# Decoder trunk on one core: the narrow gate columns' weight tiles hold high and low parts side by side, and are multiplied in two passes instead of three

**Profile.** The page is one execution under the profiler, slowest core; times in us unless marked ns, Lnnn a source line. Parts: engine busy times, 40 slices in busy tenths (PEclk is TensorE's granted clock), DMA queues, the critical chain, the costliest instruction groups (busy, mean ns, idle before and its releaser), DMA issues.

```text
span 2876.2 us, 42218 instructions
## 1 busy us (share of the span) xinstructions
PE 2768.0 (96%) x16931; PEld 2495.9 (87%) x16931; DVE 1328.4 (46%) x2130; ACT 551.7 (19%) x861; POOL 885.6 (31%) x490
## 2 busy tenths in 40 slices
PE   5999989999999999999998999999999999999998
PEld 3899955557899999999998999944999999999998
DVE  4215767773463434343437114166354443544445
ACT  4200014442231100100113123144140001010100
POOL 2322245553223232323232332200232324333330
PEclk9999989999999999999999999999999999999999
DMA  8311167776313223223112123141311111111111
GB/s 318 120 42 44 47 222 241 243 256 216 103 59 106 71 89 102 67 96 110 37 52 96 45 74 110 30 149 64 111 37 45 52 36 51 36 58 41 47 44 59
DMA packets 208122, 275.34 MB, mean 96 GB/s; under 512 B 10742, under 2 KB 152713, under 8 KB 201068
## 3 DMA queue, kind: packets, MB, share of 16 engines
q1 hardware_dynamic: 204812, 255.89, 27.2%
q10 hardware_dynamic: 3024, 16.88, 1.5%
q0 software_dynamic: 144, 0.52, 0.0%
HBM read 245.24 MB, written 28.04 MB: 95 GB/s over the span
## 4 chain that ended last, share of the span: by engine, by line
PE 90%; DVE 5%; ACT 2%; issue 1%; DMA 1%; SPq 0%; DVEq 0%; ACTq 0%
PE ps L863 69%; PE ps L881 4%; PE ps L849 2%; PE ps L1161 2%; PE ps L1005 1%; PE ps L1186 1%; DVE xT L1873 1%; PE ps L1094 1%; PE ps L1313 1%; PE ps L1121 1%; PE ps L1302 1%; PE ps L1146 1%; PE ps L1341 1%; PE ps L912 1%; PE ps L1320 1%
## 5 line engine op out<-in xcount | busy, mean ns | idle before, releaser
L764 POOL CAST whi<-stage 128x1024 fp32r<-128x1024 f32 x194 | 207.5, 1070 | 1762.6 <-PE ps L863 1297.9
L863 PE MATMUL ps<-hh,whi 128*128 128x344 f32 x2832 | 608.5, 323 | 6.2 <-issue 2.5
L863 PE MATMUL ps<-hl,whi 128*128 128x344 f32 x2832 | 602.2, 321 | 0.0
L863 PE MATMUL ps<-hh,wlo 128*128 128x344 f32 x2832 | 598.4, 320 | 0.0
L765 POOL TENSOR_TENSOR wlo<-stage,whi 128x1024 fp32r<-128x1024 f32 x194 | 519.4, 2677 | 15.5
L863 PEld LDWEIGHTS ps<-hh,whi 128*128 128x128 f32 x2832 | 475.1, 188 | 26.9 <-issue 25.2
L863 PEld LDWEIGHTS ps<-hl,whi 128*128 128x128 f32 x2832 | 480.2, 189 | 0.0
L863 PEld LDWEIGHTS ps<-hh,wlo 128*128 128x128 f32 x2832 | 472.5, 188 | 0.0
L863 PE MATMUL ps<-hid_hi,whi 128*128 128x344 f32 x1536 | 330.8, 323 | 10.7 <-DVE xT L1873 10.7
L1894 DVE TENSOR_TENSOR tmp<-tmp 128x1032 f32<-128x1032 f32 x64 | 81.4, 1271 | 532.3 <-ACT tmp L1504 532.3
L863 PE MATMUL ps<-hid_lo,whi 128*128 128x344 f32 x1536 | 326.2, 320 | 0.0
(11 more groups left out here) (342 smaller groups left out, 2539.6 us busy)
## 6 DMA issues: line engine op xcount, KB each, us to landing
stage<-in_w_ff_dram SPq DMA_DIRECT2D x128, 512.0 KB, 3.9
kpages<-in_cache_k_dram SPq DMA_DIRECT2D x128, 256.0 KB, 3.8
vpages<-in_cache_v_dram SPq DMA_DIRECT2D x128, 256.0 KB, 3.8
ada_late<-in_w_ada_dram SPq DMA_DIRECT2D x32, 1024.0 KB, 5.4
stage<-in_w_in_even_dram SPq DMA_DIRECT2D x25, 512.0 KB, 3.9
stage<-in_w_in_odd_dram SPq DMA_DIRECT2D x25, 512.0 KB, 3.9
xstore<-xT ACTq DMA_DIRECT2D x2, 4128.0 KB, 12.6
xT<-xstore SPq DMA_DIRECT2D x2, 4128.0 KB, 13.3
```

The source lines that it names most:

```text
L764: link(pool.tensor_copy(whi[:, u.c % 4, :], stage[:, u.c % 2, :]))
L863: last = pe.matmul(ps[:, 3 * t.par + c, 0:CH], w, x[:, c * CH:(c + 1) * CH], start=(k == 0 and q == 0), stop=(k == n - 1 and q == 2))
```

**Old kernel.**

- Time, median of 3 runs (lowest to highest): 2874.97 us (2873.2 to 2877.28)
- Span of the profiled execution: 2876.2 us
- TensorE busy (matmuls): 2768.0 us, 96%
- VectorE busy: 1328.4 us, 46%
- GpSimd busy: 885.6 us, 31%
- ScalarE busy: 551.7 us, 19%
- Share of the chain that ended last: PE 90%, DVE 5%, ACT 2%
- Of the chain, matmuls of line 863 (`product`): 69%
- GpSimd, line 764 (`whi`), mean of one: 1070 ns
- GpSimd, line 765 (`wlo`), mean of one: 2677 ns

**Computes.**

```python
# layer 0 (even_mixer): w_in is 1024 x 3080, the last 8 columns are fz
gb, gc, xin, q, k, v, fz = jnp.split(h @ w_in, idx, axis=-1)
logf = jax.nn.log_sigmoid((fz + b_f).astype(jnp.float32))
...
# layer 1 (odd_mixer): w_in is 1024 x 3088, the last 16 columns are gd
q, k, v, r, gd = jnp.split(h @ w_in, [QK, 2 * QK, 2 * QK + VV, 2 * QK + 2 * VV], axis=-1)
g = jax.nn.log_sigmoid((gd @ w_gk + b_gk).astype(jnp.float32)) / GLA_TAU
```

**Patch.** For the two gate tiles alone, GpSimd writes into one `whi` slot, in each block of 128 columns, the high parts of the n gate columns (n is 8 or 16) at columns 0 to n-1 and their low parts at n to 2n-1; the other columns keep what the slot held, and no `wlo` slot is written. TensorE makes two passes with that one weight tile, over `hh` and over `hl`: 48 matmuls. The consumers add the two halves: VectorE with one more small addition for the prompt and one for the samples, and in layer 1 the small weight is loaded twice, into rows 0 to 15 and 16 to 31 of `wgk`, so that its matmul adds them. The product of low weights and low activations is now also part of the sum. GpSimd's loops over the other tiles are cut around the gate tile.

```diff
-            sp.dma_start(wgk[P - 16:P, :], w_gk[0]).then_inc(gate_loaded, 16)
+            for part in range(2):
+                sp.dma_start(wgk[part * GATE_RANK:(part + 1) * GATE_RANK, :], w_gk[0]).then_inc(gate_loaded, 16)
...
+            def split_stacked(u, used, n):
+
+                pool.wait_ge(acc_done, used)
+                pool.wait_ge(w_loaded[u % 2], 16 * (u // 2 + 1))
+                src = stage[:, u % 2, :].rearrange("p (k n) -> p k n", n=P)[:, :, P - n:P]
+                dst = whi[:, u % 4, :].rearrange("p (k n) -> p k n", n=P)
+                link(pool.tensor_copy(dst[:, :, 0:n], src))
+                pool.tensor_tensor(dst[:, :, n:2 * n], src, dst[:, :, 0:n].bitcast(F32), ALU.subtract).then_inc(w_split, 1)
...
-                in_split(U_IN[l], 4, 20)
+                narrow = (12, 8)[l]
+                in_split(U_IN[l], 4, narrow - 4)
+                split_stacked(U_IN[l] + narrow, used_at[U_IN[l] + narrow - 4], (NH, GATE_RANK)[l])
+                in_split(U_IN[l], narrow + 1, 23 - narrow)
...
+            def gemm_stacked(u, t):
+
+                pe.wait_ge(w_split, u + 1)
+                acc_wait(V(t))
+                for k in range(KT):
+                    for x in (hh, hl):
+                        for c in range(3):
+                            last = pe.matmul(ps[:, 3 * (t % 2) + c, 0:CH], whi[:, u % 4, k * P:(k + 1) * P],
+                                             x[:, k, c * CH:(c + 1) * CH], start=(k == 0 and x is hh),
+                                             stop=(k == KT - 1 and x is hl))
+                last.then_inc(acc_done, 1)
...
-            gemm(V(U_IN[0] + 12), V(T_IN[0] + 12))
+            gemm_stacked(U_IN[0] + 12, T_IN[0] + 12)
...
-            gemm(V(U_IN[1] + 8), V(T_IN[1] + 8))
+            gemm_stacked(U_IN[1] + 8, T_IN[1] + 8)
...
-                tt(lf[:, 0:NB, :], ps[:, 6:8, :].rearrange("p a (b n) -> p (a b) n", n=P)[:, :, P - NH:P],
-                   bfb[:, :].unsqueeze(1).to_broadcast([P, NB, NH]), ALU.add).then_inc(nat_kept, 1)
+                fz = ps[:, 6:8, :].rearrange("p a (b n) -> p (a b) n", n=P)
+                link(tt(lf[:, 0:NB, :], fz[:, :, 0:NH], bfb[:, :].unsqueeze(1).to_broadcast([P, NB, NH]), ALU.add))
+                tt(lf[:, 0:NB, :], fz[:, :, NH:2 * NH], lf[:, 0:NB, :], ALU.add).then_inc(nat_kept, 1)
...
-                link(tt(lf[0:NS, NB, :], ps[0:NS, 7, P - NH:P], bfb[0:NS, :], ALU.add))
+                link(tt(lf[0:NS, NB, :], ps[0:NS, 7, 0:NH], bfb[0:NS, :], ALU.add))
+                link(tt(lf[0:NS, NB, :], ps[0:NS, 7, NH:2 * NH], lf[0:NS, NB, :], ALU.add))
```

More of the change, by code:

```diff
@@ L30 @@
 NG, DK, DV = 4, 128, 256
+GATE_RANK = 16
 CHUNK = 64
@@ L2294, in two_tiles @@
                 dve.wait_ge(z_scanned, h.plus(1).v)
-            dve.wait_ge(gate_loaded, 16)
+            dve.wait_ge(gate_loaded, 32)
             loop(dve, NG, 1, two_tiles, link, 2, peel=1)
```

**Predicted.** TensorE was taken as the limit in both input projections; one pass of 3.79 us less in each layer's gate tile sums to 7.6 us off the kernel before, giving 2867.4 us, range 2863.5 to 2871.5.

**Effect.** Change in run time: -0.2%.

The kernel with the change took 2867.39 us (median of 8 runs, 2864.84 to 2871.77) against 2875.31 us for the kernel before beside it (8 runs, 2872.89 to 2877.28). The medians lie 7.9 us apart; the ratio of the runs is 0.998 (95% interval 0.9971 to 0.9989), that is 3 to 8 us less. Timed again on another occasion it took 2869.67 us against 2875.1, ratio 0.9981 (0.9972 to 0.999). The forecast was 2867.4 us.

A forecast was written before the change was run, and what follows sets the result against it.

The forecast's parts named there:

- A gain of over 5.7 us: Whole kernel: faster by over 0.2% (5.7 us), chance 0.77; within 0.2% had 0.17, slower by over 0.2% had 0.06.
- The main cause: Gate tile in each layer's input projection: one pass of three, 24 matmuls, leaves TensorE's chain; 2 x 3.79 = 7.6 us less.
- GpSimd's shorter split: Both gate tiles: the split of 1070 and 2677 ns shrinks to two short instructions; GpSimd has slack, so nothing is gained.
- The small additions: VectorE after the gate tiles: the added addition is short, its result needed by TensorE only after the next tile.
- The second load of the small weight: Layer 1: one more small transfer, issued long before its use.
- No new wait: Gate tiles: still 7.6 us, longer than the copy freeing their PSUM banks and GpSimd's split of one tile.
- the later stages move as a block: Attention after layer 0's projection should move earlier as a block; layer 1's recurrence, waiting 2.3 us for VectorE, moves too.
- The rival: Attention's start: page loads and clock cost about 10 us, giving about 2877 us; no separate chance given.
- two shares of 3.8 us: Gate tiles of layers 0 and 1: each loses one pass of 3.79 us, together 7.6 us.

**Why the prediction was right.**

The forecast was 2867.4 us, in a range of 2863.5 to 2871.5; the measured medians were 2867.39 and, on another occasion, 2869.67 us. That the first meets the forecast to 0.01 us is luck: three timings of kernels with both gate tiles shortened by a pass read 7.9, 5.6 and 5.4 us under the kernel before, where 7.6 was forecast. A gain of over 5.7 us had been given a chance of 0.77; the first timing of the change has it, the second does not.

**The main cause held: one pass of three less over two weight tiles that lie on TensorE's own chain.** It had been priced by an ordinary tile of 72 matmuls at 11.36 us, 3.79 us a pass, 7.6 us in all. The gate tiles, one in each layer's input projection, measured 7.55 and 7.56 us, with no new wait behind them. Four runs show that this is the cause, and that no other part of the change adds anything that can be measured. With a third pass put back and all the rest of the change left in, the kernel took 2876.71 us against 2876.57: the gain is gone. With only the third pass taken out of the kernel before, which leaves out one of its three products, it took 2870.95 us against 2876.57, ratio 0.9982, that of the whole change (0.998 and 0.9981). With the pass taken out of eleven tiles of layer 0 it took 2834.2 us against 2876.2, 3.82 us a tile, and out of five tiles of layer 1 2858.09 against 2876.2, 3.62 us a tile.

The price has to come from the rows. The Trainium skill, "TensorE: Matmul & The Clock Gate", section "Back-to-back issue gap", gives an isolated matmul of N columns N/2.4 + 2.5 ns at the full clock, and says that in a stream each also has its weight load. As an estimate from that page, 344 columns are 146 ns and the 48 matmuls 7.0 us; the trace has 11.36 / 72 = 158 ns, and the measurement decides.

**GpSimd's shorter split was expected to gain nothing, and it gained nothing.** Its two instructions on a gate tile went from 1070 and 2677 ns to 238 and 319 in layer 0 and 293 and 459 in layer 1. GpSimd was busy 3 of 12 us there and TensorE stayed busy throughout; the run with the pass put back kept the short split and was no faster than before.

**The small additions were expected to cost nothing.** The prompt's extra VectorE addition takes 224 ns and ends at 244.8 us, in the middle of a tile that keeps TensorE busy from 243.0 to 254.4 us. The second load of the small weight left no wait on TensorE: its matmuls with that weight follow the tile before them at once (1685.99 us).

**No new wait.** The shorter tile, 7.55 us, is still longer than the 1.03 us copy by ScalarE and the 3.7 us of GpSimd's ordinary split. Even with the pass out of ten tiles in a row the chain shows nothing between them but 0.87 us of turns; after the first, which takes 8.97 us (the granted clock from 100 to 110 us is 0.83), the tiles take 7.55 to 7.60 us.

**That the later stages move as a block** was right in the mean and too smooth for a single run. TensorE's wait for VectorE at layer 1's recurrence is 2.3 us before and after, and the stretch from layer 0's gate tile to the attention's first sample scores is shorter by the pass (152.64 to 148.84 us). But the prediction saw the clock only at the attention's start, as a way to lose. The recurrence has the same: its TensorE waits, its clock falls to 1.2 GHz and comes back sooner or later. From the end of layer 1's projection to the last copy of the output the traces show 999.4 to 1004.2 us. The rival, 10 us lost to the clock at the attention's start, did not come about: from the first sample scores to the end of layer 1's projection, the attention included, the traces have 1492.5 and 1492.6 us before, and 1485.8 to 1486.8 us with both tiles shortened, of which layer 1's pass is 3.8.

**What was missed is how small 7.6 us is beside the scatter.** The forecast gave the size as a sum of two shares of 3.8 us, and each was expected to show when only that layer is changed. Layer 0 alone read 2873.96 against 2876.57 us, layer 1 alone 2875.51 against 2876.57, 2.6 and 1.1 us less, while a copy of the kernel before read 2877.57 against 2875.1 us. In each trace the tile was shorter by its 3.8 us; the total was not. Some of this goes beyond the scatter of single runs: by the means of the runs layer 1 alone gained 0.7 us, and as an estimate from 11 runs that scatter by 2 us such a mean is good to about 0.7 us. The kernels with more tiles rule out a fixed share given back. They do not rule out a loss of a microsecond or two that comes once, in layer 1: the three traces with both tiles shortened have 1003.7 to 1004.2 us after layer 1's projection, the two of before 1001.0 and 1001.1. But layer 1 alone has 1001.4, the third pass put back 1002.7, and the kernel with eleven tiles of layer 0 shortened and layer 1 untouched 1003.4. So such a stretch is also seen without the change. Why each layer alone measured less than its pass stays open. The size of the whole change is best given as 3 to 8 us, in which the 7.6 us lie at the upper end.

**What to carry to other kernels.**

Columns that need high and low parts but leave most of a weight tile unused can hold both parts side by side in it: the pass over the low weights then costs no pass at all, and the sum is made where the result is read. Price such a change by whole passes of a neighbouring tile on the chain, and count no gain for the engine that prepares the weights if nobody waits for it. When the expected gain is within the scatter of an unchanged copy, apply the same step to five or ten tiles and divide.

**What the runs showed of the hardware.**

Where TensorE pauses, the same instructions can run with different clocks afterwards. In the second 20 us of layer 1's recurrence TensorE was busy throughout and did 88 matmuls at a granted clock of 0.81 in one kernel, 88 at 0.83 in another, and 103 at 0.99 in a third. From the projection's last turns to the sums of squares behind the recurrence it was 139.0, 139.0, 137.3, 140.5 and 141.7 us in the five kernels with layer 1's old pass count (the last is the one with eleven tiles of layer 0 shortened), and 141.8, 139.1, 139.2, 139.1 and 140.6 us in the five with fewer passes there (the last has five tiles shortened). Neither group is the slower one. The Trainium skill, "TensorE: Matmul & The Clock Gate", section "What's actually happening", says that the hardware watches activity on a grid of its own that does not restart with the kernel, so that the point at which the clock rises differs from run to run. By that rule an unchanged kernel can get another slow stretch, too. The traces agree in the two of the whole change, 141.8 and 139.1 us; the two of the kernel before, 139.0 us both, do not show it.

In two traces a longer pause came with a low clock that the others do not have. In the output projection behind the recurrence TensorE pauses for VectorE before a piece of 432 matmuls. In eight of the ten traces the pause is 1.9 us and the piece takes 68.4 us. In the other two, the second of the changed kernel and the one with only the third pass taken out, the pause is 2.7 us and the piece takes 70.0 us. In the first of these two the 20 us around the pause have a granted clock of 0.91,

```profile
2020.00:2040.00 20.00, 17.76 (x103) 17.50 (x102) 4.82 (x8) 2.14 (x2) 6.76 (x4) 0.91 0.64 216
```

where the 20 us around the pause have 1.00 in each of the eight. Together that is 2.3 us, most of the 2.8 and 3.1 us by which these two are longer than the kernel before in the last stretch. Why the pause was 0.8 us longer there is not known.
